# Stick-breaking attention: logarithms three units ahead, softplus and its parts two ahead, kept weights two behind

## The chip, the cores and the metric

The program runs on one core of a Trainium2 chip. The metric is device time in microseconds (us), the median of several executions. The core has five engines, each with an instruction queue of its own that runs strictly in order: PE (TensorE, matrix products into PSUM), DVE (VectorE), ACT (ScalarE), POOL (GpSimd) and SP (it issues transfers). They wait for one another by semaphores.

## The reference

The whole reference is two recurrent layers, a stick-breaking attention layer, a dilated attention layer and their feed-forward parts, for 512 tokens and 1,024 features. Only the stick-breaking attention is touched (16 heads of 64, tiles of 128 tokens):

```python
z = jnp.einsum('bhqd,bhkd->bhqk', q_blk, kt).astype(jnp.float32) * scale
mask = key_pos[None, :] < q_pos[:, None]
log_not = jnp.where(mask, jax.nn.log_sigmoid(-z), 0.0)      # minus softplus(z)
between = lax.cumsum(log_not, axis=3, reverse=True) - log_not
a = jnp.where(mask, jnp.exp(jax.nn.log_sigmoid(z) + between), 0.0)
return jnp.einsum('bhqk,bhkd->bhqd', a.astype(vt.dtype), vt)
```

So for each head: scores, their softplus, a running sum of softplus over the keys behind, an exponential, and a product with the values.

## The kernel before

`stick_attention` works on 24 units: 8 pairs of heads, each with three units, called A, B and C here (`n` 0, 1, 2). A unit holds both heads of the pair. A and B have 384 columns a head (768 elements a row in all), C has 512 (1,024 elements). Unit number `u` is 3 times the pair plus `n`.

A unit passes through these steps, each by a function of the name given:

- `scores(u)` on PE: query-key products into `zbank(u)`, one of three double banks of PSUM (`u % 3`).
- `cap(u)` on DVE (L2036): copies the scores, limited to 40, to `z_capped` (three buffers).
- `logs(u)` on ACT: Exp (L2078), then Ln of one plus that (L2080), in place.
- `softplus(u)` on DVE (L2045): the larger of the score in PSUM and the logarithm (two buffers).
- On POOL: a triangular mask on it (`keep`, L2101), and its high part (L2114); then `low(u)` on DVE (L2051): what is left over.
- `sums(u)` on PE (L1994 to L2001): adds the running sums, with minus sign, to `zbank(u)`.
- `weights(u)` on ACT (L2087): Exp of `zbank(u)`; then `keep` on POOL masks it (the kept weights, L2101 too).
- `values(u)` on PE (L2013), and after each pair `copy_out` on DVE (L2056).

PE runs `scores` of units 0 to 2, and then in iteration `u`: `sums(u)`, `values(u - 1)`, `scores(u + 3)`. The change leaves PE's order as it is. Since `zbank(u + 3)` is the same double bank as `zbank(u)`, the scores of unit `u + 3` wait until `weights(u)` has been read out:

```python
if u >= 3:
    pe.wait_ge(s.weights, u - 2)
```

in `scores(u)`, which is `weights(u)` complete for `scores(u + 3)`. `cap(u)` waits for `scores(u)` (`s.z`), `logs(u)` for `cap(u)` (`s.capped`), and `values(u)` for its kept weights (`s.kept`). Every wait on the other engines is in the functions printed here.

Of the kernel before, what the change touches and what calls it, by code (L numbers as in the profile page):

```python
# [144 lines left out]
def sbuf(nc, name, shape, dtype):  # L145
    NAMES[name] += 1
    return nc.sbuf_tensor(f"{name}_{NAMES[name]}", shape, dtype)
# [58 lines left out]
class Stream:  # L206
# [57 lines left out]
    def low(self, dve, s, c, u):  # L264
        dve.wait_ge(s.high, c + 1 - self.ready)
        dve.tensor_tensor(self.wlo[:, u, 0:self.cols], self.raw[:, u, 0:self.cols],  # L266
                          self.whi[:, u, 0:self.cols].bitcast(F32), ALU.subtract).then_inc(s.split, 1)
# [1663 lines left out]
def stick_attention(nc, k, qk, v, out):  # L1931
# [6 lines left out]
    units = [(p, n) for p in range(pairs) for n in range(per)]  # L1938
    n_units = len(units)
# [7 lines left out]
    with ExitStack() as stack, phase(nc, "z", "capped", "exp", "log", "softplus", "masked", "high", "low", "sums", "weights",  # L1947
# [3 lines left out]
        w = stack.enter_context(sbuf(nc, "weights", [P, 2, 2, T], F32))  # L1951
# [4 lines left out]
        def zbank(u):  # L1956
            return ps[:, 2 * (u % 3):2 * (u % 3) + 2]

        def part(x, p, n):

            first = 2 * 3 * P * (2 * n + p % 2 if n < 2 else 4)
            return x[:, first:first + 2 * width[n]].rearrange("p (y i) -> p y i", y=2)

        with nc.Block() as block:
            @block.sync
            def _(sp):
                for g, w in enumerate(BIAS_WIDTH):
                    rows = bass.AP(k.bias_rows.tensor, g * DIL_HEADS * 384, [[384, DIL_HEADS], [0, P], [1, w]])
                    sp.dma_start(k.bias_by_row[g], rows).then_inc(s.bias_repeated, 16)
                sp.wait_ge(s.bias_repeated, 16 * DIL_GROUPS)  # L1970
# [57 lines left out]
            @block.vector  # L2028
            def _(dve):
                def cap(u):  # L2030
                    n = units[u][1]
                    dve.wait_ge(s.z, u + 1)
                    if u >= 3:
                        dve.wait_ge(s.log, u - 2)
                        dve.wait_ge(s.softplus, u - 2)
                    dve.tensor_scalar(zc[:, u % 3, :, 0:width[n]], zbank(u)[:, :, 0:width[n]], 40.0, None, ALU.min) \  # L2036
                        .then_inc(s.capped, 1)

                def softplus(u):
                    n = units[u][1]  # L2040
                    dve.wait_ge(s.log, u + 1)
                    if u >= 2:
                        dve.wait_ge(s.high, u - 1)
                        dve.wait_ge(s.low, u - 1)
                    dve.tensor_tensor(softp[:, u % 2, :, 0:width[n]], zbank(u)[:, :, 0:width[n]],  # L2045
                                      zc[:, u % 3, :, 0:width[n]], ALU.max).then_inc(s.softplus, 1)

                def low(u):
                    p, n = units[u]
                    dve.wait_ge(s.high, u + 1)  # L2050
                    dve.tensor_tensor(part(parts[1], p, n), softp[:, u % 2, :, 0:width[n]],  # L2051
                                      part(parts[0], p, n).bitcast(F32), ALU.subtract).then_inc(s.low, 1)

                def copy_out(p):
                    dve.wait_ge(s.out, per * (p + 1))
                    dve.tensor_copy(out[:, p], ps[:, 6 + p % 2]).then_inc(s.out_copy, 1)  # L2056
                dve.tensor_copy(signs[:], con[:, K_NEGTRI:K_NEGTRI + 2 * P]).then_inc(s.signs, 1)
                cap(0)
                cap(1)
                softplus(0)  # L2060
                low(0)
                for u in range(n_units):
                    if u + 1 < n_units:
                        softplus(u + 1)
                    if u + 2 < n_units:
                        cap(u + 2)
                    if u + 1 < n_units:
                        low(u + 1)
                    if u >= per + 1 and (u - per - 1) % per == 0:
                        copy_out((u - per - 1) // per)  # L2070
                copy_out(pairs - 1)

            @block.scalar
            def _(act):
                def logs(u):
                    z = zc[:, u % 3, :, 0:width[units[u][1]]]
                    act.wait_ge(s.capped, u + 1)
                    act.activation(z, z, ACT.Exp).then_inc(s.exp, 1)  # L2078
                    act.wait_ge(s.exp, u + 1)
                    act.activation(z, z, ACT.Ln, bias=con[:, K_ONE:K_ONE + 1]).then_inc(s.log, 1)  # L2080

                def weights(u):
                    n = units[u][1]
                    act.wait_ge(s.sums, u + 1)
                    if u >= 2:
                        act.wait_ge(s.out, u - 1)
                    act.activation(w[:, u % 2, :, 0:width[n]], zbank(u)[:, :, 0:width[n]], ACT.Exp).then_inc(s.weights, 1)  # L2087
                logs(0)
                logs(1)
                for u in range(n_units):  # L2090
                    weights(u)
                    if u + 2 < n_units:
                        logs(u + 2)

            @block.gpsimd
            def _(pool):
                def keep(x, n):

                    tiles = len(blocks[n])
                    d = x[:, :, 0:tiles * P].rearrange("p y (b i) -> p y b i", b=tiles)  # L2100
                    return pool.affine_select(out=d, in_=d, compare_op=ALU.is_gt, fill=0.0, base=0,  # L2101
                                              pattern=[[0, 2], [0, tiles], [1, P]], channel_multiplier=-1)
                for u in range(n_units + 1):
                    if u < n_units:
                        p, n = units[u]
                        pool.wait_ge(s.softplus, u + 1)
                        keep(softp[:, u % 2], n).then_inc(s.masked, 1)
                        if n < 2 and p >= 2:
                            pool.wait_ge(s.sums, per * (p - 1))
                        elif n == 2 and p:  # L2110
                            pool.wait_ge(s.sums, per * p)

                        pool.wait_ge(s.masked, u + 1)
                        pool.tensor_copy(part(parts[0], p, n), softp[:, u % 2, :, 0:width[n]]).then_inc(s.high, 1)  # L2114
                    if u >= 1:
                        pool.wait_ge(s.weights, u)
                        keep(w[:, (u - 1) % 2], units[u - 1][1]).then_inc(s.kept, 1)


def feed_forward(nc, k, layer, m, ahead):  # L2120
# [949 lines left out]
```

## Time and profile before

| | |
|---|---|
| median of 3 runs | 2057.28 us (2056.42 to 2060.61) |
| the profiled execution's own time | 2057.55 us |
| its span from first to last instruction | 2055.8 us |
| stick-breaking attention in that span | 848.3 us (first scores) to 963.0 us (last copy) |
| mean granted TensorE clock | 0.983 of full |

The span is the time from the first instruction to the last one on this core; the remaining 1.75 us of the execution lie around it. Stages are separated by barriers, so what the stage between 848.3 and 963.0 us takes longer or shorter goes to the whole time as it is, unless the next stage starts otherwise.

### The profile page before, as it was taken

The page shows a single profiled execution, that of the slowest core. Times are in us where ns is not written, and L with a number is a line of the kernel's source. Part 1 is how long each engine was busy: PE and PEld are TensorE (multiplying, and loading weights), DVE is VectorE, ACT ScalarE, POOL GpSimd, SP SyncE. Part 2 cuts the span into 40 slices and gives each one's busy share as a digit, 9 for nine tenths or more (in the row PEclk, how much of TensorE's full clock was granted, in tenths as well). Part 3 has the DMA queues.
Part 4 walks back from the last instruction along what each step waited for, and adds up shares of the span by engine and source line. Part 5 has one row for each costly group of instructions (what it writes and reads, how often), then busy time and mean ns, then how long its engine had stood idle before and what let it go on. Part 6 is the DMA issues. An engine that isn't in the chain of part 4 may idle for free. (4 is left out here: it accounts for less than half of the span.)

```text
span 2055.8 us, 27422 instructions
## 1 busy us (share of the span) xinstructions
PE 1963.7 (96%) x11214; PEld 1576.9 (77%) x11214; DVE 1164.7 (57%) x1454; ACT 850.2 (41%) x1212; POOL 340.5 (17%) x276
## 2 busy tenths in 40 slices
PE   8999899999989899888999999999999999999998
PEld 5887876687787688655788888877789878888886
DVE  4555665665565632376477457635663557735753
ACT  4246433534633432365354224333344444423432
POOL 1500614240061320143220000022000012000002
PEclk9999999999999999999999999999999999999999
DMA  6220111321012222300222232224222103232321
GB/s 240 82 82 21 44 70 55 123 82 63 20 44 83 82 82 82 113 1 24 79 97 88 93 105 100 77 98 143 82 82 83 62 25 120 76 103 98 103 85 69
DMA packets 30784, 167.67 MB, mean 82 GB/s; under 512 B 2827, under 2 KB 9635, under 8 KB 14916
## 3 DMA queue, kind: packets, MB, share of 16 engines
q1 hardware_dynamic: 30228, 165.13, 23.0%
q8 instruction: 89, 1.46, 0.3%
q10 hardware_dynamic: 432, 0.79, 0.1%
q14 instruction: 35, 0.29, 0.0%
HBM read 159.58 MB, written 10.00 MB: 82 GB/s over the span
## 5 line engine op out<-in xcount | busy, mean ns | idle before, releaser
L313 PE MATMUL psum<-inputs_high,weights_high 128*128 128x512 f32 x928 | 385.0, 415 | 19.7 <-DVE inputs_low L261 12.1
L314 PE MATMUL psum<-inputs_low,weights_high 128*128 128x512 f32 x928 | 367.8, 396 | 0.0
L315 PE MATMUL psum<-inputs_high,weights_low 128*128 128x512 f32 x928 | 367.6, 396 | 0.0
L2205 PE MATMUL psum<-inputs_high,weights_high 128*128 128x512 f32 x704 | 276.2, 392 | 0.5 <-DVE inputs_low L2349 0.5
L2207 PE MATMUL psum<-inputs_high,weights_low 128*128 128x512 f32 x704 | 274.0, 389 | 0.0
L2206 PE MATMUL psum<-inputs_low,weights_high 128*128 128x512 f32 x704 | 274.0, 389 | 0.0
L266 DVE TENSOR_TENSOR weights_low<-weights_raw,weights_high 128x2048 fp32r<-128x2048 f32 x66 | 155.0, 2349 | 155.8 <-ACT weights_high L255 155.8
L313 PEld LDWEIGHTS psum<-inputs_high,weights_high 128*128 128x128 f32 x928 | 176.6, 190 | 76.5 <-DVE inputs_low L261 14.0
L314 PEld LDWEIGHTS psum<-inputs_low,weights_high 128*128 128x128 f32 x928 | 176.9, 191 | 41.7 <-issue 5.7
L315 PEld LDWEIGHTS psum<-inputs_high,weights_low 128*128 128x128 f32 x928 | 176.3, 190 | 40.4
L2185 ACT CAST weights_high<-weights_raw 128x2048 fp32r<-128x2048 f32 (+1 forms) x72 | 119.5, 1660 | 166.4 <-PE psum L2207 166.4
L255 ACT CAST weights_high<-weights_raw 128x2048 fp32r<-128x2048 f32 x66 | 125.3, 1898 | 152.0 <-PE psum L315 139.4
L2197 DVE TENSOR_TENSOR weights_low<-weights_raw,weights_high 128x2048 fp32r<-128x2048 f32 (+1 forms) x72 | 143.7, 1996 | 33.8 <-ACT weights_high L2185 33.8
L2205 PEld LDWEIGHTS psum<-inputs_high,weights_high 128*128 128x128 f32 x704 | 132.1, 188 | 33.1 <-DVE inputs_low L2349 5.5
L2207 PEld LDWEIGHTS psum<-inputs_high,weights_low 128*128 128x128 f32 x704 | 132.1, 188 | 27.5
L2206 PEld LDWEIGHTS psum<-inputs_low,weights_high 128*128 128x128 f32 x704 | 132.2, 188 | 27.3 <-issue 0.5
L2375 DVE SCALAR_TENSOR_TENSOR conv<-up_scaled,second_parameters,conv 128x511 f32<-128x511 f32 (+1 forms) x176 | 131.0, 749 | 16.4 <-ACT conv L2289 13.2
L2205 PE MATMUL psum<-hidden_high,weights_high 128*128 128x512 f32 x352 | 137.4, 390 | 0.5
L2206 PE MATMUL psum<-hidden_low,weights_high 128*128 128x512 f32 x352 | 137.0, 389 | 0.0
L2207 PE MATMUL psum<-hidden_high,weights_low 128*128 128x512 f32 x352 | 136.9, 389 | 0.0
L2368 DVE TENSOR_TENSOR up_scaled<-psum,inverse_rms 128x512 f32<-128x512 f32 x88 | 59.8, 689 | 99.8 <-PE psum L2207 87.7
L2289 ACT ACTIVATE conv<-up_scaled,second_parameters 128x512 f32<-128x512 f32 x88 | 70.8, 815 | 92.2 <-DVE up_scaled L2368 91.9
(404 smaller groups left out, 3208.9 us busy)
## 6 DMA issues: line engine op xcount, KB each, us to landing
weights_raw<-w_stream SPq DMA_DIRECT2D x116, 1024.0 KB, 4.9
weights_raw<-w_down SPq DMA_DIRECT2D x32, 704.0 KB, 4.1
residual_parked<-residual SPq DMA_DIRECT2D x2, 2048.0 KB, 10.2
residual_back<-residual_parked SPq DMA_DIRECT2D x2, 2048.0 KB, 8.3
residual<-x_t SPq DMA_DIRECT2D x2, 1024.0 KB, 8.1
bias_by_row<-bias_rows SPq DMA_DIRECT2D x2, 1024.0 KB
bias_by_row<-bias_rows SPq DMA_DIRECT2D x1, 1536.0 KB
out_t<-residual SPq DMA_DIRECT2D x5, 256.0 KB, 2.0
```

The lines of the kernel that those rows point to most:

```text
L255: act.copy(self.whi[:, u, 0:self.cols], self.raw[:, u, 0:self.cols]).then_inc(s.high, 1)
L266: dve.tensor_tensor(self.wlo[:, u, 0:self.cols], self.raw[:, u, 0:self.cols], self.whi[:, u, 0:self.cols].bitcast(F32), ALU.subtract).then ...
L313: pe.matmul(out, hi, self.ahi[:, k], start=start and b == 0, stop=False)
L314: pe.matmul(out, hi, self.alo[:, k], start=False, stop=False)
L315: mm = pe.matmul(out, lo, self.ahi[:, k], start=False, stop=stop and b == blocks - 1)
L2185: act.copy(whi[:, c % 2, 0:cols], raw[:, c % 2, 0:cols]).then_inc(s.high, 1)
L2197: dve.tensor_tensor(wlo[:, c % 2, 0:cols], raw[:, c % 2, 0:cols], whi[:, c % 2, 0:cols].bitcast(F32), ALU.subtract).then_inc(s.split, 1)
L2205: pe.matmul(out, wh, hi, start=start, stop=False)
L2206: pe.matmul(out, wh, lo, start=False, stop=False)
L2207: return pe.matmul(out, wl, hi, start=False, stop=stop)
L2289: act.activation(y[:, n % 2, yy], up[:, n % 2, yy], ACT.Identity, scale=taps[:, layer, 2, yy, n:n + 1], bias=bias[:, layer, yy, n:n + 1]). ...
L2375: dve.scalar_tensor_tensor(y[:, n % 2, yy, back:], up[:, n % 2, yy, 0:T - back], taps[:, layer, 2 - back, yy, n:n + 1], y[:, n % 2, yy, ba ...
```

## The change

On DVE, softplus and the low part run two units ahead of PE's iteration instead of one, and `cap` three instead of two. On ACT, the logarithms run three units ahead of the weights instead of two. On POOL, the mask of the weights comes two units behind the high part instead of one. PE's queue is not changed.

```diff
                 cap(0)
                 cap(1)
                 softplus(0)
+                cap(2)
                 low(0)
+                softplus(1)
+                low(1)
                 for u in range(n_units):
-                    if u + 1 < n_units:
-                        softplus(u + 1)
                     if u + 2 < n_units:
-                        cap(u + 2)
-                    if u + 1 < n_units:
-                        low(u + 1)
+                        softplus(u + 2)
+                    if u + 3 < n_units:
+                        cap(u + 3)
+                    if u + 2 < n_units:
+                        low(u + 2)
                     if u >= per + 1 and (u - per - 1) % per == 0:
                         copy_out((u - per - 1) // per)
...
                 logs(0)
                 logs(1)
+                logs(2)
                 for u in range(n_units):
                     weights(u)
-                    if u + 2 < n_units:
-                        logs(u + 2)
+                    if u + 3 < n_units:
+                        logs(u + 3)
...
-                for u in range(n_units + 1):
+                for u in range(n_units + 2):
...
-                    if u >= 1:
-                        pool.wait_ge(s.weights, u)
-                        keep(w[:, (u - 1) % 2], units[u - 1][1]).then_inc(s.kept, 1)
+                    if u >= 2:
+                        pool.wait_ge(s.weights, u - 1)
+                        keep(w[:, u % 2], units[u - 2][1]).then_inc(s.kept, 1)
```

ACT's queue at the start of the stage, before: the rows from the logarithms of unit 1 to the weights of unit 1 (`z_capped<-z_capped` is Exp or Ln of the logarithms; 2x384 is a unit A or B, 1024 a unit C).

```order
L2078 ACTIVATE z_capped<-z_capped 128x2x384
L2080 ACTIVATE z_capped<-z_capped,constants 128x2x384
L2087 ACTIVATE weights<-psum 128x2x384
L2078 ACTIVATE z_capped<-z_capped 128x1024
L2080 ACTIVATE z_capped<-z_capped,constants 128x1024
L2087 ACTIVATE weights<-psum 128x2x384
```

The same place of the changed kernel:

```order
L2081 ACTIVATE z_capped<-z_capped 128x2x384
L2083 ACTIVATE z_capped<-z_capped,constants 128x2x384
L2081 ACTIVATE z_capped<-z_capped 128x1024
L2083 ACTIVATE z_capped<-z_capped,constants 128x1024
L2090 ACTIVATE weights<-psum 128x2x384
L2081 ACTIVATE z_capped<-z_capped 128x2x384
L2083 ACTIVATE z_capped<-z_capped,constants 128x2x384
L2090 ACTIVATE weights<-psum 128x2x384
```

Between the weights of unit 0 and those of unit 1 stood the logarithms of unit 2; now those of unit 3 stand there.

POOL's queue at the start of the stage, before (softplus masks, high parts, and the masks of the weights):

```order
L2101 AFFINE_SELECT softplus<-softplus 128x2x256
L2114 CAST weights_high<-softplus 128x768
L2101 AFFINE_SELECT softplus<-softplus 128x2x128
L2114 CAST weights_high<-softplus 128x768
L2101 AFFINE_SELECT weights<-weights 128x2x256
L2101 AFFINE_SELECT softplus<-softplus 128x2x128
L2114 CAST weights_high<-softplus 128x1024
L2101 AFFINE_SELECT weights<-weights 128x2x128
```

The same place of the changed kernel:

```order
L2105 AFFINE_SELECT softplus<-softplus 128x2x256
L2118 CAST weights_high<-softplus 128x768
L2105 AFFINE_SELECT softplus<-softplus 128x2x128
L2118 CAST weights_high<-softplus 128x768
L2105 AFFINE_SELECT softplus<-softplus 128x2x128
L2118 CAST weights_high<-softplus 128x1024
L2105 AFFINE_SELECT weights<-weights 128x2x256
L2105 AFFINE_SELECT softplus<-softplus 128x2x256
```

The mask of the weights of unit 0 (a unit A) stood before the high part of a unit C, and now stands behind it.

## Rows read from the trace of the kernel before

**Rows 1.** The waits, 848.3 to 963 us: total, times, longest.

```profile
ACT weights L2087 <- PE psum L2001: 38.6, 23, 4.9
DVE softplus L2045 <- ACT z_capped L2080: 13.0, 11, 2.1
PE psum L1994 <- DVE weights_low L2051: 10.3, 7, 5.1
```

**Rows 2.** ACT's timeline: start, duration, instruction, idle before and releaser.

```profile
863.56 0.81 ACT L2087 ACTIVATE weights<-psum 128x768 f32<-128x768 f32 x1 [2.52 <-PE psum L2001]
...
903.65 0.84 ACT L2078 ACTIVATE z_capped<-z_capped 128x768 f32<-128x768 f32 x1 [0.60 <-DVE z_capped L2036]
904.53 0.94 ACT L2080 ACTIVATE z_capped<-z_capped,constants 128x768 f32<-128x768 f32 x1
907.14 1.02 ACT L2087 ACTIVATE weights<-psum 128x1024 f32<-128x1024 f32 x1 [1.67 <-PE psum L2001]
...
951.02 0.81 ACT L2087 ACTIVATE weights<-psum 128x768 f32<-128x768 f32 x1 [1.64 <-PE psum L2001]
951.72 1.05 ACT L2078 ACTIVATE z_capped<-z_capped 128x1024 f32<-128x1024 f32 x1
952.81 1.15 ACT L2080 ACTIVATE z_capped<-z_capped,constants 128x1024 f32<-128x1024 f32 x1
953.88 0.81 ACT L2087 ACTIVATE weights<-psum 128x768 f32<-128x768 f32 x1
```

**Rows 3.** PE's timeline in the stage's steady part (same columns).

```profile
902.12 0.87 PE L2013 MATMUL psum<-weights,stick_v 128*64 128x128 f32 x8
903.10 0.92 PE L1981 MATMUL psum<-stick_qk 64*128 64x384 f32 x4
903.94 0.45 PE L1994 MATMUL psum<-weights_high,minus_ones 128*128 128x384 f32 x1
...
905.50 0.28 PE L1994 MATMUL psum<-weights_low,minus_ones 128*128 128x128 f32 x1
905.91 0.50 PE L1999 MATMUL psum<-weights_high,minus_ones 128*128 128x512 f32 x1
...
906.71 0.39 PE L2001 MATMUL psum<-weights_low,minus_ones 128*128 128x512 f32 x1
...
908.21 1.13 PE L1981 MATMUL psum<-stick_qk 64*128 64x512 f32 x4 [0.32 <-ACT weights L2087]
```

**Rows 4.** DVE's timeline in the stage.

```profile
863.93 1.23 DVE L2051 TENSOR_TENSOR weights_low<-softplus,weights_high 128x1024 fp32r<-128x1024 f32 x1 [0.76 <-POOL weights_high L2114]
...
897.83 1.21 DVE L2036 TENSOR_SCALAR z_capped<-psum 128x1024 f32<-128x1024 f32 x1
899.39 0.96 DVE L2051 TENSOR_TENSOR weights_low<-softplus,weights_high 128x768 fp32r<-128x768 f32 x1 [0.35 <-POOL weights_high L2114]
901.52 1.23 DVE L2045 TENSOR_TENSOR softplus<-psum,z_capped 128x1024 f32<-128x1024 f32 x1 [1.18 <-ACT z_capped L2080]
902.67 0.95 DVE L2036 TENSOR_SCALAR z_capped<-psum 128x768 f32<-128x768 f32 x1
```

**Rows 5.** POOL's timeline in the stage.

```profile
899.43 1.42 POOL L2101 TENSOR_SCALAR_AFFINE_SELECT weights<-weights 128x512 f32<-128x512 f32 x1
902.82 0.42 POOL L2101 TENSOR_SCALAR_AFFINE_SELECT softplus<-softplus 128x256 f32<-128x256 f32 x1 [1.97 <-DVE softplus L2045]
903.37 1.04 POOL L2114 CAST weights_high<-softplus 128x1024 fp32r<-128x1024 f32 x1
```

**Rows 6.** DVE's last copy of the stage.

```profile
962.31 0.69 DVE L2056 COPY stick_out<-psum 128x512 f32<-128x512 f32 x1 [3.38 <-PE psum L2013]
```

**Rows 7.** PE's timeline at the stage's start (scores of unit 3).

```profile
858.98 1.65 PE L1981 MATMUL psum<-stick_qk 64*128 64x128 f32 x8 [0.90 <-ACT weights L2087]
```

**Rows 8.** Stretches: length, then busy us (x) of PE, PEld, DVE, ACT, POOL; PEclk, DMA share, GB/s.

```profile
295.00:300.00 5.00, 2.54 (x22) 0.92 (x20) 3.61 (x5) 3.64 (x5) 0.00 (x0) 1.00 0.26 49
...
855.00:860.00 5.00, 3.26 (x16) 2.69 (x16) 3.65 (x4) 1.85 (x3) 1.88 (x3) 0.61 0.53 196
```

## The prediction

> **What bounds the kernel now.** Only the stick-breaking stage is touched, so I read that stage alone: first its waits, then the timeline of each engine over one pair of heads. From the weights of unit 1 (863.56) to those of unit 21 (951.02) [rows 2] it takes 87.46 us for 20 units, that is 13.12 us a pair.
>
> The waits name no engine that is full. ACT waits 38.6 us for PE's sums, DVE 13.0 us for the logarithms, and PE 10.3 us for the low parts, 5.1 of them once at the start [rows 1]. So a ring of steps sets the pace. The logarithms of unit u + 2 stand behind the weights of unit u on ACT; they lead through softplus, mask, high part and low part to the sums and the weights of unit u + 2. One turn serves two units. The capped scores that these logarithms need are there in time or nearly so: of one turn the Exp at 903.65 waited 0.60 us for its cap [rows 2], not for more. There is a second ring that the reader must keep in view. PE computes the scores of unit u + 3 only when the weights of unit u are read out, since both use the same double bank. PE's queue has them right behind: the scores of a unit C at 908.21 wait for weights that began at 907.14 and took 1.02 [rows 2, 3]. In the kernel before nothing on ACT or DVE needs those scores soon.
>
> **The change part by part.** No instruction is added or removed; all of it is order.
>
> *The logarithms, three units ahead.* ACT's queue becomes weights(u), logs(u + 3), weights(u + 1). logs(u + 3) needs cap(u + 3), this needs scores(u + 3), and these need weights(u). So between two weights on ACT there now stands a chain over three engines that can't be overlapped with itself: weights(u), scores(u + 3) on PE, cap(u + 3) on DVE, Exp and Ln on ACT, then weights(u + 1). Before, the logarithms behind weights(u) were those of u + 2, whose scores PE had made one iteration earlier.
>
> Its length, for u in A or B (u + 3 has the same width as u):
>
> - weights 0.81 [rows 2], hand-over to PE 0.05 (908.21 less 907.14 less 1.02) [rows 2, 3]
> - scores 0.92 [rows 3] (A has as many columns as B: 384 a head), hand-over 0.05, taken as PE's other one
> - cap 0.95 and hand-over 0.03 (903.65 less 902.67 less 0.95) [rows 2, 4]
> - Exp to the start of Ln 0.88 (904.53 less 903.65) [rows 2]
> - Ln 0.94 less an overlap of 0.08, as 953.88 follows 952.81 and its 1.15 [rows 2]: 0.86
>
> Sum 4.55 us. For C: weights 1.02, 0.05, scores 1.13, 0.05, cap 1.21, 0.03, Exp to Ln 1.09 (952.81 less 951.72), Ln 1.07 [rows 2 to 4]: 5.65 us. A pair is 2 x 4.55 + 5.65 = 14.75 us, against 13.12 before.
>
> Is anything beside it longer? PE's longest work next to the chain is the sums of a C, 903.94 to 907.10, 3.16 us. In it PE waited for the low part, from 905.50 to 905.91, where matmuls of that size need some 0.1 [rows 3]; so 2.86 us of work. It starts with the end of scores(u + 3) and has 0.05 + 0.95 + 0.03 + 0.88 + 0.86 = 2.77 us until ACT is free. That is a tie, and I count nothing; at most it is 0.1 us a pair.
>
> *Softplus and parts, two units ahead.* softplus(u + 2) starts when logs(u + 2) end, beside weights(u) and scores(u + 3), 1.8 us long; it needs 0.95 to 1.23 [rows 4], so cap(u + 3) finds DVE free. The low part comes behind the cap and is needed only one iteration later. This removes PE's wait for low parts, 10.3 less the first 5.1, so 5.2 us [rows 1]. It gains nothing, as PE then waits for the weights instead.
>
> *The kept weights, two behind.* POOL masks the weights of an A behind the high part of the following C. From the end of Ln of this C: 0.03 and softplus 1.23 [rows 4], 0.07, mask to cast 0.55, cast 1.04 [rows 5]. Now DVE's low part and POOL's mask become ready together. At 899.39 DVE was first, and the mask of 512 elements begun at 899.43 took 1.42 and ended 0.50 behind DVE's instruction [rows 4, 5]. So add 0.03, the low part of a C 1.23 [rows 4], and 0.50. PE then needs 0.05 and the values of an A 0.87 less 0.07 of overlap [rows 3]. Together 5.53 us. The scores that follow in PE's queue could otherwise have begun at -0.08 + 4.55 + 0.81 + 0.05 = 5.33. So 0.20 us a pair are lost there. The other two masks are short and early.
>
> *This lock in the notes.* The Trainium skill, "SBUF — State Buffer", in the part on practical consequences, has DVE instructions with two SBUF inputs and GpSimd instructions that read SBUF shut each other out, whichever starts first; a low part has two such inputs, and these rows agree. By a rule of shared bandwidth the mask would merely be stretched and the slip would be near 0.
>
> *The stage's start.* DVE now has cap(2) and low(1) early, but PE still gets low(0) first, whose chain (cap, Exp, Ln, softplus, mask, cast) is unchanged. Its scores of unit 3 run 858.98 to 860.63 [rows 7]; cap and logarithms of unit 3 then end at 863.5, just where weights(1) begin anyway (863.56) [rows 2]. So nothing until there.
>
> *The sum to unit 21.* logs(u + 3) exist up to u = 20, so the chain holds for the 20 steps from weights(1) to weights(21): 13 short ones x 4.55 = 59.15, 7 long x 5.65 = 39.55, and 6 slips x 0.20 = 1.2. Together 99.9, less 87.46: **+12.4 us**.
>
> *The tail.* Before, weights(21) began at 951.02 and the last copy ended at 963.00: 11.98 us [rows 2, 6]. Now the mask of weights(21) stands behind the high part of unit 23, whose logarithms end just as weights(21) begin. By the terms above that mask ends 4.75 us behind the start of weights(21); then values 0.85, sums of the C 2.86, weights 1.06, mask 0.5, values 1.1, copy 0.75: 11.87. So -0.1 us. But PE has nothing to do for some 4 us before these values. At the stage's start it waited 5.1 us [rows 1], and the granted clock was 0.61 in the next stretch [rows 8], so down at its level of 1.2 GHz for part of it: scores of an A took 1.65 there, not some 0.92 [rows 3, 7]. If that happens in the tail, sums and values cost about 2 us more. I take half, **+1.0 us**.
>
> Sum: 12.4 - 0.1 + 1.0 = +13.3 us on the profiled execution's 2057.55, so 2070.9; the median stands 0.3 below that execution, which gives **2070.6 us**.
>
> **The rivals.** A difference under 0.2% (4 us) can hardly be told from none here.
>
> *It gets faster (chance 0.05).* The scores would have to reach ACT without holding it. Then PE's waits for low parts in the steady part go, 5.2 us [rows 1]: 2052 us. What speaks for it is that DVE and PE do wait for late parts before the change. Against it: the ring of three double banks is in the program. It decides from the point where the chain over a pair is below 13.12 us; 1.6 us a pair would have to be missing from 14.75, more than all hand-overs together, 0.4 us.
>
> *The order makes no difference (0.04).* If weights, scores and caps overlap by a few tenths more than the rows show, and PE's wait for the mask does not come up, the chain comes near the old pace: 2057 us, up to 2060 with half the loss.
>
> *Only the chain (part of the main case).* Without slips and without a slow clock in the tail: +11.2 - 0.1, 2068.4 us.
>
> *TensorE's clock falls in the steady part (0.08).* PE will idle 1 to 1.5 us in each unit. A stretch with only 2.54 us of 5 busy still had the full clock [rows 8], which speaks against it. At 1.2 GHz the scores grow by 0.7 us (1.65 less 0.92) [rows 3, 7], 2.2 us or more a pair, and the sums of a C, at nearly twice 2.86 us, pass the 2.77 us by 2: 4.2 us a pair, 28 over the stage, 2099 us if throughout; a third of the time gives 2080. The Trainium skill, "Perfetto Trace Analysis", Matmul Optimizations, says that the engine scales with its use and that matmuls should run back to back; by this the change thins PE's work out for nothing.
>
> **How the numbers follow.** The main case (chain, slips, tail) has 0.83 and its own range is 2067 to 2075, from the chain alone to a full slow tail with 0.3 us a pair for hand-overs and the tie at the sums of a C. To hold 8 in 10 with the unknown costs of overlap on both sides, 2064 to 2077. Slower holds the main case and the clock, 0.91; same 0.04; faster 0.05.
>
> **What would show it.** In the profile of the changed kernel ACT's weights should hardly wait for PE's sums; instead Exp should wait for the cap once in every unit, 2 to 2.4 us (all of the chain that is not ACT's), and DVE's cap for PE's scores. weights(1) to weights(21) should take about 100 us; PE should no longer wait for low parts but for weights, and for POOL's mask at the values of each A. The stage should end near 975 to 977. I am wrong if the weights of successive units follow in less than 4.4 us, if ACT still waits for the sums, or if the clock in the stage is below 0.95 after 865 us.

## The result: 2071.8 us, 0.64% slower

The changed kernel took 2071.8 us (median of 6 runs, 2066.6 to 2076.2) against 2058.2 us before. The ratio is 1.0064, with a 95% interval of 1.0050 to 1.0078. That is 13.6 us more; +13.3 was forecast. The profiled execution took 2072.64 us, its span is 2070.9.

| | before | after |
|---|---|---|
| first scores to last copy of the stage | 114.65 | 131.28 |
| first scores to weights(0) | 9.76 | 10.00 |
| weights(0) to weights(1) | 5.45 | 5.47 |
| weights(1) to weights(21), 20 steps | 87.46 | 102.39 |
| weights(21) to the last copy | 11.98 | 13.42 |

So the stage grew by 16.6 us in the profiled execution. The span grew by 15.1, as the stage's first scores came 2.2 us earlier than before (code ahead of it is the same) and 0.6 us were added behind it.

The waits of the changed kernel, 846 to 978 us: total, times, longest. They answer to [rows 1].

```profile
ACT z_capped L2081 <- DVE z_capped L2036: 51.5, 23, 2.7
...
DVE z_capped L2036 <- PE psum L1981: 21.8, 22, 2.0
...
PE psum L1981 <- ACT weights L2090: 16.5, 16, 1.9
...
ACT weights L2090 <- PE psum L2001: 11.2, 4, 8.5
```

ACT's wait for PE's sums is gone except for four, and one of these, 8.5 us, is in the tail. In its place stands a wait that was short before: Exp waits for the cap, the cap for PE's scores, the scores for ACT's weights. The first two occur in nearly every one of the 24 units, the third in 16. That is the chain.

One pair in ACT's timeline of the changed kernel, against [rows 2] (start, duration, instruction, idle before):

```profile
910.99 1.02 ACT L2090 ACTIVATE weights<-psum 128x1024 f32<-128x1024 f32 x1
914.50 1.06 ACT L2081 ACTIVATE z_capped<-z_capped 128x1024 f32<-128x1024 f32 x1 [2.49 <-DVE z_capped L2036]
915.59 1.15 ACT L2083 ACTIVATE z_capped<-z_capped,constants 128x1024 f32<-128x1024 f32 x1
916.64 0.79 ACT L2090 ACTIVATE weights<-psum 128x768 f32<-128x768 f32 x1
919.45 0.84 ACT L2081 ACTIVATE z_capped<-z_capped 128x768 f32<-128x768 f32 x1 [2.02 <-DVE z_capped L2036]
920.33 0.94 ACT L2083 ACTIVATE z_capped<-z_capped,constants 128x768 f32<-128x768 f32 x1
921.17 0.79 ACT L2090 ACTIVATE weights<-psum 128x768 f32<-128x768 f32 x1
924.47 0.85 ACT L2081 ACTIVATE z_capped<-z_capped 128x768 f32<-128x768 f32 x1 [2.51 <-DVE z_capped L2036]
925.35 0.94 ACT L2083 ACTIVATE z_capped<-z_capped,constants 128x768 f32<-128x768 f32 x1
926.23 1.02 ACT L2090 ACTIVATE weights<-psum 128x1024 f32<-128x1024 f32 x1
```

From weights to weights it is 5.65 us behind a C and 4.53 behind an A; these were forecast as 5.65 and 4.55. The last step, behind a B, took 5.06 instead of 4.53. PE's timeline shows why (same columns, against [rows 3]):

```profile
912.07 1.13 PE L1981 MATMUL psum<-stick_qk 64*128 64x512 f32 x4 [0.32 <-ACT weights L2090]
...
914.47 1.08 PE L2013 MATMUL psum<-weights,stick_v 128*64 128x512 f32 x4
917.49 0.93 PE L1981 MATMUL psum<-stick_qk 64*128 64x128 f32 x8 [1.94 <-ACT weights L2090]
...
919.52 0.63 PE L1999 MATMUL psum<-weights_high,minus_ones 128*128 128x384 f32 x1
...
921.04 1.55 PE L2013 MATMUL psum<-weights,stick_v 128*64 128x128 f32 x8
922.52 0.92 PE L1981 MATMUL psum<-stick_qk 64*128 64x384 f32 x4
```

PE idles 1.94 us for the weights of an A. From 919 us on, matmuls of 384 columns take 0.63 us, and the values of an A 1.55 us where they took 0.87 [rows 3]: TensorE runs at its level of 1.2 GHz (granted clock 0.50 from 920 to 922 us), until the scores at 922.52. The values are late by that, and so are the scores and everything behind them.

Of the 20 steps, the 13 behind an A or B would take 4.53 each and the 7 behind a C 5.66, 98.5 us together. The other 3.9 us of 102.39 are in longer steps such as this one; that the clock is behind them is tested below. The granted clock by stretches of the changed kernel (length, busy us (x) of PE, PEld, DVE, ACT, POOL, then the clock) was down in the same part of the stage:

```profile
865.00:885.00 20.00, 16.50 (x94) 9.35 (x93) 13.56 (x14) 10.87 (x13) 7.11 (x12) 1.00 0.08 30
885.00:905.00 20.00, 15.76 (x91) 10.15 (x88) 12.75 (x14) 10.88 (x13) 7.03 (x12) 0.91 0.00 1
...
925.00:945.00 20.00, 17.42 (x82) 10.25 (x81) 11.64 (x13) 10.44 (x12) 6.23 (x11) 0.83 0.00 0
```

The tail in the changed kernel: POOL's last high part with the masks of an A's and a B's weights behind it, DVE's last low part, PE's values of the A, ACT's last weights, DVE's last copy (against [rows 6]).

```profile
966.01 1.04 POOL L2118 CAST weights_high<-softplus 128x1024 fp32r<-128x1024 f32 x1
967.00 1.99 POOL L2105 TENSOR_SCALAR_AFFINE_SELECT weights<-weights 128x512 f32<-128x512 f32 x2
```

```profile
967.08 1.63 DVE L2051 TENSOR_TENSOR weights_low<-softplus,weights_high 128x1024 fp32r<-128x1024 f32 x1 [1.69 <-POOL weights_high L2118]
```

```profile
967.69 1.55 PE L2013 MATMUL psum<-weights,stick_v 128*64 128x128 f32 x8 [2.94 <-POOL weights L2105]
```

```profile
974.08 1.02 ACT L2090 ACTIVATE weights<-psum 128x1024 f32<-128x1024 f32 x1 [8.47 <-PE psum L2001]
```

```profile
976.77 0.69 DVE L2056 COPY stick_out<-psum 128x512 f32<-128x512 f32 x1 [7.46 <-PE psum L2013]
```

PE waited 2.94 us for the mask that stands behind the high part of the last unit. Behind that wait its clock was down: 0.50 from 967 to 972 us, and 1.55 us for the values.

### The profile page after: what moved, and what is told of

Same layout as the page of the kernel before. It is cut to its first block and busy times, and to the rows that moved or that the text cites. A ratio compares the mean times of both kernels' runs of the same rounds, so it can differ in the third digit from the quotient of the medians.

```text
span 2070.9 us, 27422 instructions
## 1 busy us (share of the span) xinstructions
PE 1968.2 (95%) x11214; PEld 1582.3 (76%) x11214; DVE 1166.4 (56%) x1454; ACT 849.6 (41%) x1212; POOL 333.6 (16%) x276
## 5 line engine op out<-in xcount | busy, mean ns | idle before, releaser
L313 PEld LDWEIGHTS psum<-inputs_high,weights_high 128*128 128x128 f32 x928 | 176.8, 190 | 73.9 <-DVE inputs_low L261 13.6
```

What stands on the lines that cost most here:

```text
L313: pe.matmul(out, hi, self.ahi[:, k], start=start and b == 0, stop=False)
```

## The experiments

Ten runs. The three single moves and the split of Ln and Exp shared one chip, the three without a cap and the filled one a second, the masks put back and the changed kernel again a third, each time beside the kernel before.

### The three moves one by one

**Only the logarithms.** ACT's queue of the change, nothing else.

```diff
                 logs(1)
+                logs(2)
                 for u in range(n_units):
                     weights(u)
-                    if u + 2 < n_units:
-                        logs(u + 2)
+                    if u + 3 < n_units:
+                        logs(u + 3)
```

> Only ACT's queue of the change: logarithms three units ahead; DVE and POOL as before. Theory (the chain weights, scores, cap, logarithms, weights over three engines sets the pace): the steady part alone makes it slower, weights(1) to weights(21) takes 98.5 us at the full clock against 87.5, up to 102 with clock dips; the start costs some 2 us more, as cap(2) comes late for logs(2); the tail is some 3 us shorter, as the mask of weights(21) is not behind the high part of unit 23. Together +10 to +14 us, Exp waits for the cap in every unit. Rival (the kept weights two behind make the loss): within 3 us of before.

Measured: 2069.5 us against 2058.6, ratio 1.0052 (1.0031 to 1.0072). In its profile the 20 steps take 100.85 us, again 4.53 and 5.66 with a few longer ones, and the tail 9.16. So this one move brings the steady loss by itself.

**Only the masks.** POOL's queue of the change, nothing else.

```diff
-                for u in range(n_units + 1):
+                for u in range(n_units + 2):
...
-                    if u >= 1:
-                        pool.wait_ge(s.weights, u)
-                        keep(w[:, (u - 1) % 2], units[u - 1][1]).then_inc(s.kept, 1)
+                    if u >= 2:
+                        pool.wait_ge(s.weights, u - 1)
+                        keep(w[:, u % 2], units[u - 2][1]).then_inc(s.kept, 1)
```

> Only POOL's queue of the change: the mask of the weights two units behind; ACT and DVE as before. Theory of the chain alone says: no chain of scores and logarithms between weights, so no loss from it. But worked out from the same durations, the mask of weights(u) then waits for the high part of u + 2, whose logarithms come only behind weights(u); values(u) and the scores behind them follow late: 30.4 us for two pairs against 26.2, so 15.2 us a pair and some +14 us, with PE waiting for POOL's mask in every unit. Rival (a mask has slack of its own and costs little): within 3 us of before.

Measured: 2077.3 us, ratio 1.0088 (1.0072 to 1.0104): +18.6 us, more than the whole change and more than worked out. In its profile the 20 steps take 103.92 us and the tail 15.07. PE waits for POOL ahead of the values, 23.4 us in 16 waits over the stage. That is in about two units of three, and not in every one as expected. Three in a row from its timeline:

```profile
905.43 0.87 PE L2013 MATMUL psum<-weights,stick_v 128*64 128x384 f32 x4 [1.08 <-POOL weights L2101]
...
909.98 1.08 PE L2013 MATMUL psum<-weights,stick_v 128*64 128x512 f32 x4 [1.28 <-POOL weights L2101]
...
915.24 0.87 PE L2013 MATMUL psum<-weights,stick_v 128*64 128x128 f32 x8 [1.50 <-POOL weights L2101]
```

So the same move costs much here and, as a run below shows, little in the changed kernel. There the logarithms are three ahead, so softplus and the high parts come earlier; that this is the reason is read from the order of the queues and not tested by a run of its own. The parts of the change don't add up: +10.9 and +18.6 alone, +13.6 together.

**Only DVE.** DVE's queue of the change, nothing else.

```diff
                 softplus(0)
+                cap(2)
                 low(0)
+                softplus(1)
+                low(1)
                 for u in range(n_units):
-                    if u + 1 < n_units:
-                        softplus(u + 1)
-                    if u + 2 < n_units:
-                        cap(u + 2)
-                    if u + 1 < n_units:
-                        low(u + 1)
+                    if u + 2 < n_units:
+                        softplus(u + 2)
+                    if u + 3 < n_units:
+                        cap(u + 3)
+                    if u + 2 < n_units:
+                        low(u + 2)
```

> Only DVE's queue of the change. Apart from the start and from where the copies of the results stand it is the same sequence as before. Theory: within 1 us of before. Rival (the low parts behind a later cap hold PE up): 3 us slower or more, with PE waiting longer for low parts.

Measured: 2055.9 us, ratio 0.9996 (0.9984 to 1.0007): no change clear of the noise, as expected. Read as a sequence, softplus(k), cap(k + 1), low(k) is what stood there before; only the loop's index moved, the start, and where the copies stand.

**The masks put back.** The changed kernel with POOL's queue as before; beside it, on the same chip, the changed kernel again.

```diff
-                for u in range(n_units + 2):
+                for u in range(n_units + 1):
...
-                    if u >= 2:
-                        pool.wait_ge(s.weights, u - 1)
-                        keep(w[:, u % 2], units[u - 2][1]).then_inc(s.kept, 1)
+                    if u >= 1:
+                        pool.wait_ge(s.weights, u)
+                        keep(w[:, (u - 1) % 2], units[u - 1][1]).then_inc(s.kept, 1)
```

> The changed kernel as it is, on one chip with the next run. Expected: +12 to +15 us against before, steady part 98.5 us plus clock dips of 0 to 4 us, tail 13.4 us.

> The changed kernel with POOL's queue as before (masks of the weights one unit behind). Theory (in the changed kernel the masks two behind cost in the tail alone): weights(1) to weights(21) unchanged at 98.5 us plus clock dips, the tail 9 us instead of 13.4: 3 to 5 us faster than the changed kernel, still +8 to +11 us against before. Rival (the masks are part of the steady loss): the 20 steps get shorter by 1 us or more beyond the dips, most of the loss goes.

Measured: the changed kernel 2072.2 us, ratio 1.0069 (1.0053 to 1.0086); with the masks put back 2067.8, ratio 1.0046 (1.0032 to 1.0061). The medians are 4.4 us apart; the two intervals overlap, and the profiles show where the difference lies. In them the 20 steps take 102.01 and 101.59 us, the tails 13.42 and 9.16. PE's wait for the mask of the last A is down to 0.83 us and the clock is up when it ends:

```profile
967.59 0.87 PE L2013 MATMUL psum<-weights,stick_v 128*64 128x128 f32 x8 [0.83 <-POOL weights L2105]
```

So in the changed kernel the masks two behind cost 4.3 us in the tail, and the steady part does not see them.

### The length of the chain

**Ln and Exp of different units.** ACT runs weights(u), Ln of u + 2, Exp of u + 3. DVE as in the change, masks one behind.

```diff
                 for u in range(n_units):
                     weights(u)
                     if u + 2 < n_units:
-                        logs(u + 2)
+                        ln(u + 2)
+                    if u + 3 < n_units:
+                        exp(u + 3)
```

> ACT's queue is weights(u), Ln of unit u + 2, Exp of unit u + 3; DVE as in the change, POOL as before. Theory: the chain between two weights loses Ln (3.6 us in A and B, 4.5 in C, 11.7 a pair), and the old ring loses Exp; then PE's own work with its wait for the weights, some 12.0 us a pair, is the bound. weights(1) to weights(21) 79 to 82 us, in all -6 to -9 us against before. Rival (not this chain but the load of ACT or the masks hold the stage): no faster than before.

Measured: 2062.6 us, ratio 1.0016 (1.0004 to 1.0029). The expected gain of 6 to 9 us did not come: the 20 steps take 94.94 us, 14.24 a pair, less than in the changed kernel but more than before, where 79 to 82 us were expected. The theory had missed DVE's order. Cap and softplus around one Ln, on ACT and on DVE, from this kernel's profile:

```profile
903.10 0.79 ACT L2093 ACTIVATE weights<-psum 128x768 f32<-128x768 f32 x1
903.79 1.14 ACT L2086 ACTIVATE z_capped<-z_capped,constants 128x1024 f32<-128x1024 f32 x1
907.08 0.84 ACT L2081 ACTIVATE z_capped<-z_capped 128x768 f32<-128x768 f32 x1 [2.16 <-DVE z_capped L2036]
907.83 0.79 ACT L2093 ACTIVATE weights<-psum 128x768 f32<-128x768 f32 x1
```

```profile
904.96 1.23 DVE L2045 TENSOR_TENSOR softplus<-psum,z_capped 128x1024 f32<-128x1024 f32 x1 [1.55 <-ACT z_capped L2086]
906.10 0.95 DVE L2036 TENSOR_SCALAR z_capped<-psum 128x768 f32<-128x768 f32 x1
```

The cap of u + 3 stands behind the softplus of u + 2, and this waits for Ln. So Ln is still in a chain between two weights, with softplus too: weights, Ln, softplus, cap, Exp, weights, 903.10 to 907.83 here.

**No cap, three ahead.** The changed kernel, with Exp reading the scores straight from PSUM. The limit is applied in the softplus instruction.

```diff
                 def logs(u):
                     z = zc[:, u % 3, :, 0:width[units[u][1]]]
-                    act.wait_ge(s.capped, u + 1)
-                    act.activation(z, z, ACT.Exp).then_inc(s.exp, 1)
+                    act.wait_ge(s.z, u + 1)
+                    if u >= 3:
+                        act.wait_ge(s.softplus, u - 2)
+                    act.activation(z, zbank(u)[:, :, 0:width[units[u][1]]], ACT.Exp).then_inc(s.exp, 1)
...
-                    dve.tensor_tensor(softp[:, u % 2, :, 0:width[n]], zbank(u)[:, :, 0:width[n]],
-                                      zc[:, u % 3, :, 0:width[n]], ALU.max).then_inc(s.softplus, 1)
+                    dve.scalar_tensor_tensor(softp[:, u % 2, :, 0:width[n]], zc[:, u % 3, :, 0:width[n]], 40.0,
+                                             zbank(u)[:, :, 0:width[n]], ALU.min, ALU.max).then_inc(s.softplus, 1)
```

and all calls of `cap` removed.

> The changed kernel, but with no cap (as in the run with the logarithms two ahead). Theory: the chain between two weights falls from 4.53 and 5.66 us to 3.56 and 4.41, 11.5 us a pair; PE's own work with its wait for the weights, 11.8 to 12.1 a pair, is then the bound. weights(1) to weights(21) 79 to 82 us at the full clock, the tail still long (13 us): -4 to -8 us against before. Rival (something else in the changed order costs, such as masks or PE's idle time): slower than before still.

Measured: 2045.6 us against 2057.3, ratio 0.9949 (0.9932 to 0.9965). That is 11.7 us faster, more than the 4 to 8 expected, though the 20 steps take 84.36 us and not 79 to 82. The rest came elsewhere: the tail is 10.70 us instead of the expected 13, and weights(0) come 8.04 us behind the first scores instead of 9.76 before. The whole stage is only 5.7 us shorter than before (108.94 against 114.65); the other part of the profiled execution's gain lies outside it.

The limit now comes after Exp and Ln. The function is the same as long as the logarithm of an exponential that has overflowed is still a number, which no run here shows.

The same with the masks one unit behind:

> As the last one, but the masks of the weights one unit behind, as before the change. Theory: the same steady part, 79 to 82 us, and a tail of 9 us instead of 13: -8 to -12 us against before, the fastest of all. Rival (two behind is of use once the chain is short): no faster than with the masks two behind.

Measured: 2046.1 us, ratio 0.9959 (0.9945 to 0.9973), steps 84.33, tail 9.17. The shorter tail is in the profile, but the medians don't tell the two apart. ACT's timeline of this kernel:

```profile
903.11 1.03 ACT L2078 ACTIVATE z_capped<-psum 128x1024 f32<-128x1024 f32 x1 [1.23 <-PE psum L1981]
904.17 1.15 ACT L2080 ACTIVATE z_capped<-z_capped,constants 128x1024 f32<-128x1024 f32 x1
905.23 0.79 ACT L2087 ACTIVATE weights<-psum 128x768 f32<-128x768 f32 x1
907.04 0.81 ACT L2078 ACTIVATE z_capped<-psum 128x768 f32<-128x768 f32 x1 [1.02 <-PE psum L1981]
907.89 0.94 ACT L2080 ACTIVATE z_capped<-z_capped,constants 128x768 f32<-128x768 f32 x1
908.86 0.81 ACT L2087 ACTIVATE weights<-psum 128x768 f32<-128x768 f32 x1
...
913.42 1.02 ACT L2087 ACTIVATE weights<-psum 128x1024 f32<-128x1024 f32 x1 [0.95 <-PE psum L2001]
```

The step behind a C takes 4.37 us: that is the chain, worked out as 4.41. The one behind an A takes 3.63, chain and PE at once (Ln ends at 908.83, PE's sums at 908.82). The one behind a B takes 4.56, and there the weights wait for PE's sums of a C. That makes 12.55 us a pair, and not the 11.8 to 12.1 expected. These steps read as if the longer of chain and PE's work counts step by step, not the larger of their totals over a pair.

**No cap, two ahead.** The same edit, with the logarithms two ahead and the masks one behind.

> No cap: Exp reads the scores straight from PSUM, and the limit of 40 is applied in the softplus instruction (smaller of logarithm and 40, then larger of that and the score; the same function as long as the logarithm of a huge number is a number). ACT two units ahead, masks one behind, as before the change; DVE's start as in the change. Theory: this ring (weights, logarithms of u + 2, softplus, high and low part, sums, weights of u + 2) does not contain the cap, so it stays near 13.0 us a pair: 0 to -3 us. Rival (DVE's load or its order limits): clearly faster, -6 us or more, as DVE loses 3.1 us of work a pair.

Measured: 2047.4 us, ratio 0.9954 (0.9936 to 0.9972). Steps 83.04 us, 12.5 a pair, tail 11.94. The gain of 9.9 us was larger than the ring's length allows, so this expectation missed and the rival's size is nearer. In the profiled execution the stage is 5.7 us shorter than before: weights(0) come 1.6 us earlier, the 20 steps take 4.4 us less, and the tail is as long as before. The remainder of the gain lies outside the stage or between the runs.

For the steps there is a likely cause. Before, one Exp in each pair waited 0.60 us for its cap, as at 903.65 [rows 2]; without the cap ACT has one wait for scores left in the stage, 1.3 us at its start. A pair became 0.66 us shorter. The sizes agree, but no run takes this apart from DVE's lighter load.

All three without a cap are within 2 us of each other, so with the short chain three units ahead make no difference in the whole. In the profiles three ahead cost 1.3 us in the steps (84.33 against 83.04) and save 2.8 us in the tail (9.17 against 11.94), with the masks one behind in both. All three beat both kernels.

### The clock

**Filled.** The changed kernel with matmuls of a zero weight tile added to the values: three for a C, one for an A.

```diff
+                def spare(p, n):
+                    for m in range((1, 0, 3)[n]):
+                        y = m % 2
+                        pe.matmul(ps[64 * y:64 * y + 64, 6 + p % 2, :], nought[:], qk[:, p, :], start=False, stop=False,
+                                  skip_group_check=True)
...
-                    for jt, first, end in blocks[n]:
+                    for m, (jt, first, end) in enumerate(blocks[n]):
+                        if m == len(blocks[n]) - 1:
+                            spare(p, n)
```

The zero tile itself, and DVE's instruction that clears it ahead of the stage's first cap, are left out of the lines shown.

> The changed kernel, with matmuls of a zero weight tile added into the outputs' banks (they add 0): three before the last values of a C, one before those of an A, in time in which PE otherwise waits for weights. Theory (clock dips add 3 to 4 us to weights(1) to weights(21) of 102.4): with PE busier the granted clock of the steady part stays at 1.00 and the 20 steps take 98.3 to 99.5 us; 2 to 4 us less in all than the changed kernel, a smaller spread between runs. Rival (the long steps have another cause, such as masks): 102 us or more, and the added matmuls make it slower.

Measured: 2069.3 us, ratio 1.0060 (1.0043 to 1.0076). The steps are now alike through the stage: from weights(2) on, 4.53 or 4.54 behind an A or B and 5.65 or 5.66 behind a C. The first one, at the stage's start with the clock still down (0.86 from 866 to 872 us), took 6.14, so the 20 take 100.14 instead of the 98.3 to 99.5 expected. The 19 behind it take 94.00 us, where the same 19 take 97.81 in the changed kernel. Granted clock in this kernel, same columns as above:

```profile
885.00:905.00 20.00, 19.07 (x104) 10.68 (x102) 14.47 (x16) 10.84 (x12) 7.54 (x14) 1.00 0.00 1
...
925.00:945.00 20.00, 19.31 (x107) 11.13 (x107) 15.03 (x14) 11.32 (x14) 7.87 (x13) 1.00 0.00 1
```

The clock is 1.00 where it was 0.91 and 0.83, with more work on PE. So the uneven steps of the changed kernel come from the clock, and the even ones are the chain. In the medians the gain is 1.6 to 1.9 us (+12.0 against the kernel before, where the changed kernel has +13.6 and +13.9), less than the 2 to 4 expected, and the intervals overlap; what is shown is the evenness of the steps. Part of the gain is spent again: the added matmuls stand in the tail too, which takes 13.27 us although its clock is 1.00.

## Why the prediction came out, and what in it did not

**The chain: right, in mechanism and size.** Forecast 4.55 and 5.65 us a step, measured 4.53 and 5.66. Removing the cap from it took the step behind a C to 4.37 and turned the loss into a gain; moving the logarithms alone brought most of the loss.

**DVE's part: nothing, right.** PE's wait for low parts went, as forecast (one of 5.1 us at the start is left), and DVE's queue alone changed nothing clear of the noise.

**The slip at the masks, 0.20 us a pair: wrong, it is 0.** I had read the mask of 1.42 us [rows 5] as what happens when a mask directly follows a cast beside a low part. There the mask had waited for its weights: they ended at 899.36, as the cast did, and the mask began at 899.43, 0.04 behind the low part.

```profile
898.53 0.83 POOL L2114 CAST weights_high<-softplus 128x768 fp32r<-128x768 f32 x1
898.55 0.81 ACT L2087 ACTIVATE weights<-psum 128x768 f32<-128x768 f32 x1 [1.64 <-PE psum L2001]
```

Two behind, the weights are long there. POOL goes straight from the cast to the mask and is first; it is DVE that waits. POOL's and DVE's rows of the changed kernel:

```profile
918.62 1.04 POOL L2118 CAST weights_high<-softplus 128x1024 fp32r<-128x1024 f32 x1
919.61 0.64 POOL L2105 TENSOR_SCALAR_AFFINE_SELECT weights<-weights 128x512 f32<-128x512 f32 x1
```

```profile
919.69 1.63 DVE L2051 TENSOR_TENSOR weights_low<-softplus,weights_high 128x1024 fp32r<-128x1024 f32 x1 [0.27 <-POOL weights_high L2118]
```

The mask takes 0.64 us and the low part 1.63 instead of 1.23 [rows 4]. By the Trainium skill, "SBUF — State Buffer", practical consequences, whoever starts first keeps the other out. Both places agree with it: the first keeps its usual length (the mask 0.64 here, the low part 0.96 there), and the second is the longer for it. I had the order wrong. The trace of before had this order too, with the mask first and a low part of 1.41 us:

```profile
904.36 0.42 POOL L2101 TENSOR_SCALAR_AFFINE_SELECT weights<-weights 128x256 f32<-128x256 f32 x1
...
904.44 1.41 DVE L2051 TENSOR_TENSOR weights_low<-softplus,weights_high 128x1024 fp32r<-128x1024 f32 x1 [0.83 <-POOL weights_high L2114]
```

So one of the announced signs did not come: PE was to wait for POOL's mask at the values of each A, and it did so twice in the whole stage, both in the tail (2.94 and 0.81 us).

**The clock in the steady part: a rival at 0.08, and it happened in part.** It was priced as 28 us if throughout. It came in single steps, 0.5 to 0.8 us longer each and one 1.3, and cost 3.9 us in the profiled execution. The prediction named a clock below 0.95 behind 865 us as a sign that it is wrong, and this sign came: from 865 to 965 us the granted clock was 0.91. One stretch with 2.54 us of 5 busy at full clock [rows 8] was no proof that regular gaps are safe. The gaps were also put too small: 1 to 1.5 us in each unit were forecast, and PE waits 1.9 us for the weights of each A. This term was missing from the sum.

**The tail: +0.9 forecast, +1.44 measured, with two misses that partly cancel.** The mask behind the last high part, PE's idle time and the lower clock behind it were all there, and with the masks put back the tail is 9.16 us. But the mask was first here as well (967.00, the low part 967.08), so PE's values began 3.65 us behind the start of weights(21) and not 4.8 us. The clock cost more than the allowance of 1.0 us, and more than its full price of 2: the values took 0.6 us longer than forecast at full clock, and the sums of the C 4.9 us instead of 2.86, together 2.7.

So in the profiled execution the stage is 16.6 us longer where 13.3 was forecast: chain 11.0 for 11.2, slips 0 for 1.2, clock in the steady part 3.9 for 0, tail 1.4 for 0.9, start 0.3 for 0. The medians came within 1.2 us of the forecast. The chain, which is most of the sum, was understood; that the number is so near is luck. Misses of the opposite sign partly cancel, and what lies outside the stage differs from one execution to the next.

## What to carry to other kernels

Running a step further ahead helps only if what feeds it is ahead too. Before moving a step in an in-order queue, follow its inputs back: if they lead to the instruction that now stands just ahead of it, the queue has been closed into a chain that is paid once a turn. Buffers decide this: with three double banks, scores can't be three units ahead of the weights, whatever the other queues do. Whether such a chain costs anything is a question of its length: 14.75 us a pair was longer than the 13.12 before and cost time; without the cap, three ahead took 12.55 us a pair and two ahead 12.5, and made no difference.

When two limits are near each other, take the longer one step by step, not over the whole pattern. And when a row's duration contains a contention, look at which side came first and why, before using it at another place.

## What was not expected of the hardware

TensorE's granted clock fell although no gap in PE's records of the steady part was longer than 2 us. PE waits 0.3, 1.9 and 0.9 us in the three units of a pair, and from 865 to 962 us its records fill 81.1 us; the granted clock of this stretch was 0.91, over 20 us at a time 0.83 to 1.00. In the kernel before they fill 85.1 us of the same stretch, at 1.00. With added matmuls it was 1.00 from 872 us to the end of the 20 steps. Equal gaps did not act alike: the clock fell behind the 1.9 us ahead of 887.45 and 917.49, and stayed up behind those ahead of 872.73 and 902.75.

Runs of one kernel differ with the clock: the changed kernel took 2066.6 us at a mean granted clock of 0.985 and 2076.2 at 0.978, and the kernel without a cap and masks one behind 2044.4 at 0.990 and 2052.7 at 0.984. The kernel before the change does it too, 2052.8 at 0.988 and 2060.6 at 0.983. The spread between runs thus goes with the clock, and differences of a few us need many runs.
